# The last projection of a two-block sequence model: pairs of output tiles as 2x2 block products with seven multiplications

## The chip, the core and the metric

The kernel runs on one core of one Trainium2 chip. The metric is the device time of one execution in microseconds (us). The engines are named as in the profile: PE (TensorE, matmuls), PEld (its weight loads), DVE (VectorE), ACT (ScalarE), POOL (GpSimd) and SP (SyncE). POOL and SP do little but issue DMAs here.

## The reference, cut to what matters

Two blocks run one after the other on a sequence of 512 positions with 2048 features. Only the very last step is touched by the change:

```python
def second_block(x, norm_g, w_in, q_norm_g, k_norm_g, rel_bias, w_out):
    ...
        mixed = jnp.concatenate([merge_heads(ya) * jax.nn.silu(ga),
                                 merge_heads(yb) * jax.nn.silu(gb)], axis=-1)
        x = x + jnp.einsum('bse,ed->bsd', mixed, w_out[layer])
    return x
```

`mixed` is 512 x 2048 and `w_out` is 2048 x 2048, all in 32-bit floats. `x` is the normalised result of the first block.

## The kernel before, in words

Activations lie transposed: a tile has 128 features as partitions and the 512 positions as columns. `KT` is 16, so `mixed` is 16 such tiles in the tensor `big`. Every 32-bit operand of a large product is cut into a high part (rounded to the format that PE takes at its fast rate) and a low part (what is left), and a product is the sum of three: high by high, high by low, low by high. The high parts of the activations are in `act_hi`, the low parts in `act_lo`.

The weights come in units. A unit is one output tile: 16 blocks of 128x128, 1 MB, in one of two slots `raw[0]`, `raw[1]`. The last projection is the units `U_O2` (140) to `U_END` (156), 16 of them. What happens for a unit:

- SP loads it into its slot (`loads`, L289) as soon as `hi` and `lo` tell that the unit that lay there was cut.
- ACT makes the high part `w_hi` in four pieces of 512 columns (`hi`, L457 to L463), after the product two units earlier (`unit`).
- DVE makes the low part `w_lo` in four pieces of 512 columns (`lo`, L920 to L925).
- PE (`gemm`, L1630; its matmuls are all recorded at L1619) runs 16 x 3 matmuls of 512 columns into one of two PSUM banks, `gemm0` and `gemm1`, and then increments `unit`.
- DVE (`out_tile`, L1589) makes `X2`, the residual tile times a column of parameters times `R1` (L1597), and adds the PSUM bank to it (L1601), which increments `evac`.
- POOL stores the sum and loads the next residual tile (L441 to L445).

`projection(U_O2, ...)` (L2016) runs the 16 units in order. Its first unit starts while DVE and ACT still cut the last tiles of `mixed` (`operand_hi` L908, `operand_lo` L1577). An engine executes its instructions in program order, so an instruction that waits on a semaphore holds up everything behind it on the same engine; this holds for the order in which DVE, ACT and SP come to their work. Semaphores count up; `wait_ge` waits until one has reached a value.

## Time and profile before

| | us |
|---|---|
| median of 3 runs | 1891.58 |
| the runs | 1891.37, 1891.58, 1894.61 |
| the profiled execution's own time | 1891.41 |
| its span (first to last instruction) | 1889.9 |
| granted clock of PE, mean | 1.0 (2.4 GHz) |

The page of the profile gives busy time by engine, the span in 40 slices, the chain of work that ended last, and groups of instructions by line. The trace behind it can be asked for every instruction of a stretch in order of time, for who waited for whom, for the DMAs with their time from issue to landing, and for the busy time of stretches. A matmul's recorded length includes the way through the array; how fast matmuls follow each other is read from their starts.

### The profile page before, as it was taken

To read this page: it belongs to the slowest core of one execution; us is meant where nothing else is said; L and a number is where in the kernel's file an instruction comes from. 1 tells how busy PE (TensorE), PEld (TensorE's weight loads), DVE (VectorE), ACT (ScalarE), POOL (GpSimd) and SP (SyncE) were. 2 spreads that over 40 slices of the span, in tenths; PEclk is the share of its full clock that TensorE was granted. 3 is DMA by queue.
4 is the path that set the end of the run, shared out by engine and by line. 5 is a ranking of instruction groups with operands and counts; after the bars stand their busy time and mean duration, and the time that the engine had idled before them with its cause. 6 is when DMAs were issued, how large, how long until landed. Compare 5 with 4: busy or idle time off the path is not lost.

```text
span 1889.9 us, 26855 instructions
## 1 busy us (share of the span) xinstructions
PE 1874.8 (99%) x8848; PEld 1556.6 (82%) x8848; DVE 1202.9 (64%) x2246; ACT 838.4 (44%) x1645; POOL 112.1 (6%) x172
## 2 busy tenths in 40 slices
PE   9999999999999999999999999999999999999999
PEld 7788888888888888888888888888888888888887
DVE  6564687788777865734467575757575757576333
ACT  5653455454454544523344343434343434344111
POOL 0100011101111010001000000000000000000100
PEclk9999999999999999999999999999999999999999
DMA  8722333233332322344333434343434343433441
GB/s 329 288 100 72 84 111 101 100 89 100 100 98 102 90 88 101 121 146 144 141 121 110 153 113 149 111 148 110 146 114 141 118 138 122 136 119 130 147 153 67
DMA packets 67666, 238.64 MB, mean 126 GB/s; under 512 B 8352, under 2 KB 32544, under 8 KB 47136
## 3 DMA queue, kind: packets, MB, share of 16 engines
q1 hardware_dynamic: 57744, 202.40, 30.9%
q0 software_dynamic: 9728, 35.49, 6.8%
q8 instruction: 29, 0.48, 0.1%
q14 instruction: 21, 0.17, 0.0%
q10 hardware_dynamic: 144, 0.10, 0.0%
HBM read 211.32 MB, written 26.64 MB: 126 GB/s over the span
## 4 chain that ended last, share of the span: by engine, by line
PE 87%; DVE 8%; issue 2%; DMA 2%; ACT 1%; DVEq 0%; SPq 0%; POOL 0%; ACTq 0%
PE gemm L1619 75%; PE pb L1619 12%; DVE scratch L1135 1%; DVE w_lo L925 1%; DMA scratch<-in_w_ab 1%; DVE act_lo L934 1%; PE pb L1622 0%; DVE scratch L1127 0%; DMA raw<-in_w 0%; DMA way_w<-scratch 0%; DVE scratch L1133 0%; DVE scratch L1286 0%; ACT w_hi L463 0%; DVE scratch L1285 0%; DVE turn_t L1223 0%
## 5 line engine op out<-in xcount | busy, mean ns | idle before, releaser
L1619 PE MATMUL gemm<-act_hi,w_hi 128*128 128x512 f32 x2304 | 918.0, 398 | 0.2 <-DVE act_lo L934 0.2
L1619 PE MATMUL gemm<-act_lo,w_hi 128*128 128x512 f32 x2320 | 902.9, 389 | 1.6 <-DVE w_lo L925 1.6
L1619 PE MATMUL gemm<-act_hi,w_lo 128*128 128x512 f32 x2304 | 899.3, 390 | 0.0
L1619 PEld LDWEIGHTS gemm<-act_hi,w_lo 128*128 128x128 f32 x2304 | 432.4, 188 | 93.1
L1619 PEld LDWEIGHTS gemm<-act_lo,w_hi 128*128 128x128 f32 x2320 | 436.5, 188 | 85.9 <-ACT w_hi L463 1.9
L463 ACT ACTIVATE w_hi<-raw 128x512 fp32r<-128x512 f32 x616 | 337.1, 619 | 378.5 <-PE gemm L1619 357.3
L1619 PEld LDWEIGHTS gemm<-act_hi,w_hi 128*128 128x128 f32 x2304 | 433.3, 188 | 83.2 <-issue 0.8
L925 DVE TENSOR_TENSOR w_lo<-raw,w_hi 128x512 fp32r<-128x512 f32 x624 | 398.7, 694 | 152.2 <-ACT w_hi L463 146.0
L1619 PEld LDWEIGHTS pb<-scratch 128*128 128x128 f32 x932 | 135.4, 192 | 33.5 <-issue 8.1
L1619 PE MATMUL pb<-scratch 128*128 128x128 f32 (+3 forms) x932 | 141.9, 279 | 7.2 <-DVE scratch L1288 5.1
L1474 DVE SCALAR_TENSOR_TENSOR scratch<-gemm,scratch 128x512 f32<-128x512 f32 x24 | 16.6, 691 | 93.6 <-PE gemm L1619 93.6
L403 POOL TENSOR_TENSOR scratch<-scratch,cst 128x256 f32<-128x256 f32 x56 | 47.4, 852 | 416.3 <-DVE scratch L1199 242.1
L470 ACT ACTIVATE scratch<-scratch 128x512 f32<-128x512 f32 x56 | 35.2, 628 | 80.3 <-DVE scratch L1136 46.9
L1135 DVE SCALAR_TENSOR_TENSOR scratch<-scratch,par 128x511 f32<-128x511 f32 (+2 forms) x72 | 54.0, 750 | 9.7 <-DVE scratch L1133 2.5
L797 ACT ACTIVATE scratch<-big 128x512 f32 (+1 forms) x16 | 10.1, 632 | 108.7 <-DVE big L1388 108.7
L482 ACT ACTIVATE scratch<-pb,eps 128x512 f32<-128x512 f32 x41 | 28.1, 685 | 60.9 <-PE pb L1619 60.9
L1388 DVE TENSOR_TENSOR big<-gemm,scratch 128x512 f32 (+1 forms) x16 | 11.0, 687 | 69.2 <-PE gemm L1619 69.2
L659 ACT ACTIVATE scratch<-pb 128x128 f32<-128x128 f32 x40 | 11.0, 276 | 77.9 <-PE pb L1619 77.9
L1446 DVE TENSOR_TENSOR w_lo_t<-scratch,w_hi_t 128x640 fp32r<-128x640 f32 x30 | 23.4, 821 | 31.4 <-ACT w_hi_t L833 31.4
L436 POOL DMA_DIRECT2D scratch<-in_rel x7 | 3.8, 538 | 637.1 <-DVE scratch L1537 637.1
L833 ACT ACTIVATE w_hi_t<-scratch 128x640 fp32r<-128x640 f32 x30 | 20.5, 731 | 47.0 <-DMA scratch<-way_w 47.0
L472 ACT ACTIVATE scratch<-scratch 128x512 f32<-128x512 f32 x56 | 35.4, 632 | 1.8
(301 smaller groups left out, 1662.5 us busy)
## 6 DMA issues: line engine op xcount, KB each, us to landing
raw<-in_w SPq DMA_DIRECT2D x154, 1024.0 KB, 4.8
way_w<-scratch SPq DMA_DIRECT2D x15, 640.0 KB, 5.1
scratch<-way_w SPq DMA_DIRECT2D x60, 160.0 KB, 3.2
scratch<-in_rows_in POOLq DMA_DIRECT2D x6, 1024.0 KB, 8.3
scratch<-way_v SPq DMA_DIRECT2D x96, 64.0 KB, 1.9
big<-in_xT POOLq DMA_DIRECT2D x4, 1024.0 KB, 9.5
...
```

The lines of the kernel that those rows point to most:

```text
L403: nc.gpsimd.tensor_tensor(v3(blk(ML, NB * (k % 2), 2)), pair(AT, 0), C[f"level{k}"].rearrange("p (c t) -> p c t", c=1).broadcast_to([P, 2, ...
L463: A(w_hi[slot][:, c], raw[slot][:, c], ACT.Copy).then_inc(sem["hi"], 1)
L470: st.then(A(E, SS, ACT.Exp, scale=-1.0))
L472: A(E, E, ACT.Exp, scale=-1.0).then_inc(sem[done], 1)
L482: st.then(A(dst, src, ACT.Ln, bias=eps[:, 0:1], scale=scale))
L833: A(in_order(WBH, SLOTS)[:, s], by_row(WB, SLOTS)[:, s], ACT.Copy).then_inc(sem["a_wh"], 1)
L925: V.tensor_tensor(w_lo[slot][:, c], raw[slot][:, c], w_hi[slot][:, c].bitcast(F32), ALU.subtract)\
L934: V.tensor_tensor(act_lo[:, t], big[:, t], act_hi[:, t].bitcast(F32), ALU.subtract).then_inc(sem["act_lo"], 1)
L1135: st.then(V.scalar_tensor_tensor(Y[:, 3 - k:], SS[:, :S - 3 + k], tap(k), Y[:, 3 - k:], ALU.mult, ALU.add))
L1446: V.tensor_tensor(in_order(WBL, SLOTS)[:, s], by_row(WB, SLOTS)[:, s], in_order(WBH, SLOTS)[:, s].bitcast(F32), ALU.subtract).then_inc(sem ...
L1474: V.scalar_tensor_tensor(dst, bank[slot(j)][:, :], SCALE if j == 0 else 1.0, R12, ALU.mult, ALU.mult)\
L1619: return nc.tensor.matmul(out, a, b, start=start, stop=stop, skip_group_check=skip)
```

## The change

The units `U_O2` and `U_O2 + 1` (the first pair of output tiles) stay as they are. Each later pair of tiles, `g` = 1 to 7, is computed as a 2x2 block product by seven multiplications (Strassen's scheme in Winograd's form) over 12 of the 16 k-tiles, and plainly over the other four (`REST`: k-tiles 6, 14, 7, 15).

- The operand blocks: the weights of two output tiles by two groups of six k-tiles (`A11`, `A12`, `A21`, `A22`, 768 columns each), and the activations of the same two groups by the two halves of the 512 positions (`B11` to `B22`, six tiles by 256 columns).
- Nine products for a pair, in PE's order `M1 M6 M5 M7 M2 M3 R1 M4 R2`. An `M` is 6 x 3 matmuls of 256 columns; an `R` (the four other k-tiles of one output tile) is 4 x 3 matmuls of 512 columns.
- Four sums of the activation blocks, made once (`tops_sums`, 6 x 256 columns each), and their high and low parts (`tops_hi` on ACT, `tops_lo` on DVE).
- Four sums of the weight blocks for each pair on DVE (`w_sum`, 768 columns each), then high parts on ACT (`pair_hi`) and low parts on DVE (`pair_lo`), 768 columns for an `M` and 512 for an `R`. The nine parts go through five places in `w_hi` and `w_lo`.
- Inside a pair results are read from PSUM between products: `M1` is copied by ACT (`first_product`), DVE adds to it after `M6`, `M5` and `M7` (`after_m6`, `after_m5`, `after_m7`, 256 columns each), and the sums go into the residual tiles (`first_base`, `second_base`). `c_s` and `c_mid` count these; PE waits for them before it writes those halves of the banks again. `out_base` and `out_done` are what L1597 and L1601 were.
- The weights of a pair are loaded in six pieces by SP (`pair_load`), each as soon as the last reader of its place is done.
- The weights of these 14 units are put in the order of the blocks beforehand, on the host (`paired`).
- Some semaphores elsewhere are joined into one (`dn_turn`, `v_turn` and `w_turn` into `turn`, `a_vtok` and `b_vtok` into `v_lo`, and so on); the waits on them stay at the same places with other numbers. The three weight buffers become one tensor each, cut into the same two slots.

The core of the diff:

```diff
+SK = 6
+HALF = S // 2
+PAIRS = KT // 2
+REST = [6, 14, 7, 15]
+SLOT_OF = [0, 1, 2, 3, 4, 0, 1, 2, 3]
+A11, A21, R1W, A22, A12, R2W = (slice(o, o + n) for o, n in (
+    (0, WB_COLS), (WB_COLS, WB_COLS), (2 * WB_COLS, len(REST) * P),
+    (KT * P, WB_COLS), (KT * P + WB_COLS, WB_COLS), (KT * P + 2 * WB_COLS, len(REST) * P)))
+M1P, M6P, M5P, M7P, M2P, M3P, R1P, M4P, R2P = range(9)
+NP = 9
...
+        SOURCE = [raw_t[:, A11], raw_t[:, A11], Z, raw_t[:, A21], raw_t[:, A12], Z, raw_t[:, R1W], raw_t[:, A22], raw_t[:, R2W]]
...
+            for g in range(2, PAIRS):
+                sp.wait_ge(sem["p_sum"], 4 * g - 4)
+                for n, j in ((0, M6P), (2, M7P), (1, M2P), (4, R1P), (3, M4P), (5, R2P)):
+                    sp.wait_ge(sem["lo"], NP * g + (j + 1 - NP + HI0))
+                    pair_load(g, n)
...
+            with pool.Fori(1, PAIRS) as g:
                 for s in range(2):
-                    pool.wait_ge(sem["evac"], 2 * i + (U_O2 + s + 1))
-                    pool.dma_start(outT[2 * i + s], blk(OUTS, NB * s, NB)).then_inc(sem[f"o2_st{s}"], 16)
-                    pool.dma_start(blk(XIN, NB * s, NB), x1_dram[2 * i + s + 2]).then_inc(sem[f"o2_x{s}"], 16)
+                    pool.wait_ge(sem["o2_xf"], 2 * g + (s - 1))
+                    pool.dma_start(blk(XIN2, NB * s, NB), x1_dram[2 * g + s]).then_inc(sem[f"o2_x{s}"], 16)
+                for s in range(2):
+                    pool.wait_ge(sem["evac"], 2 * g + (U_O2 - 1 + s))
+                    pool.dma_start(outT[2 * g + (s - 2)], blk(OUTS, NB * s, NB)).then_inc(sem[f"o2_st{s}"], 16)
...
+            def tops_hi(i):
+                n = T_HI[i]
+                act.wait_ge(sem["t_dve"], 4 if i else 3)
+                A(t_hi(n), t_raw(n), ACT.Copy).then_inc(sem["t_hi"], 1)
+            def pair_hi(g, j):
+                if j in (M1P, M2P, M4P, R1P, R2P):
+                    n = {M1P: 0, M2P: 1, M4P: 3, R1P: 4, R2P: 5}[j]
+                    act.wait_ge(sem[f"piece_in{n}"], piece_at(g))
+                else:
+                    act.wait_ge(sem["p_sum"], 4 * g + ({M5P: SUM1, M6P: SUM2, M7P: SUM3, M3P: SUM4}[j] - 3))
+                if j >= 5:
+                    act.wait_ge(sem["unit"], NP * g + (j - 4 + U_PAIR))
+                elif not isinstance(g, int):
+                    act.wait_ge(sem["unit"], NP * g + ((j + 6 if j < 4 else 5) - NP + U_PAIR))
+                else:
+                    act.wait_ge(sem["unit"], U_O2 + 1 if j < 2 else U_O2 + 2)
+                A(w_slot(w_hi_all, j), SOURCE[j], ACT.Copy).then_inc(sem["hi"], 1)
+            def first_product(g):
+                act.wait_ge(sem["unit"], NP * g + (M1P + 1 + U_PAIR))
+                A(M1S, bank[0][:, 0:HALF], ACT.Copy).then_inc(sem["c_s"], 1)
...
-            with act.Fori(0, KT // 2 - 1) as i:
-                for j in range(2):
-                    u0 = U_O2 + j
-                    hi(2 * i + u0 + 2, u0 % 2)
+            tops_hi(0)
+            tops_hi(1)
+            tops_hi(2)
+            pair_hi(1, M1P)
+            pair_hi(1, M6P)
+            tops_hi(3)
+            pair_hi(1, M5P)
+            pair_hi(1, M7P)
+            first_product(1)
+            for j in range(4, NP):
+                pair_hi(1, j)
+            with act.Fori(2, PAIRS) as g:
+                for j in range(5):
+                    pair_hi(g, j)
+                pair_tail(g)
...
+            def tops_sums():
+                V.tensor_tensor(B12, B12, B11, ALU.subtract).then_inc(sem["t_dve"], 1)
+                dve.wait_ge(sem["t_dve"], 1)
+                V.tensor_tensor(t_raw(T_SECOND), B22, B12, ALU.subtract).then_inc(sem["t_dve"], 1)
+                dve.wait_ge(sem["t_dve"], 2)
+                V.tensor_tensor(t_raw(T_THIRD), t_raw(T_SECOND), B11, ALU.subtract).then_inc(sem["t_dve"], 1)
+                V.tensor_tensor(t_raw(T_FOURTH), B21, t_raw(T_SECOND), ALU.subtract).then_inc(sem["t_dve"], 1)
+            def tops_lo(i):
+                n = T_HI[i]
...
+            def w_sum(g, n):
+                if n == SUM1:
+                    dve.wait_ge(sem["piece_in2"], piece_at(g))
+                    dve.wait_ge(sem["piece_in3"], piece_at(g))
+                    if not isinstance(g, int):
+                        dve.wait_ge(sem["lo"], NP * g + (M3P + 1 - NP + HI0))
+                    ins = V.tensor_tensor(Z, raw_t[:, A21], raw_t[:, A22], ALU.add)
+                elif n == SUM3:
+                    dve.wait_ge(sem["piece_in0"], piece_at(g))
+                    dve.wait_ge(sem["p_sum"], 4 * g - 3)
+                    ins = V.tensor_tensor(raw_t[:, A21], raw_t[:, A11], raw_t[:, A21], ALU.subtract)
+                elif n == SUM2:
+                    dve.wait_ge(sem["lo"], NP * g + (M1P + 1 + HI0))
+                    dve.wait_ge(sem["p_sum"], 4 * g - 2)
+                    ins = V.tensor_tensor(raw_t[:, A11], Z, raw_t[:, A11], ALU.subtract)
+                else:
+                    dve.wait_ge(sem["piece_in1"], piece_at(g))
+                    dve.wait_ge(sem["lo"], NP * g + (M5P + 1 + HI0))
+                    dve.wait_ge(sem["p_sum"], 4 * g - 1)
+                    ins = V.tensor_tensor(Z, raw_t[:, A12], raw_t[:, A11], ALU.subtract)
+                ins.then_inc(sem["p_sum"], 1)
+            def pair_lo(g, j):
+                dve.wait_ge(sem["hi"], NP * g + (j + 1 + HI0))
+                V.tensor_tensor(w_slot(w_lo_all, j), SOURCE[j], w_slot(w_hi_all, j).bitcast(F32), ALU.subtract).then_inc(sem["lo"], 1)
...
+            def out_base(g, s):
+                if not isinstance(g, int) or g:
+                    dve.wait_ge(sem["evac"], 2 * g + (U_O2 - 1 + s))
+                dve.wait_ge(sem[f"o2_x{s}"], 16 * g + 16)
+                V.scalar_tensor_tensor(X2[s], blk(XIN2, NB * s, NB), par[:, bass.ds(2 * g + (s + C_FIN), 1)], R1, ALU.mult, ALU.mult)\
                     .then_inc(sem["o2_xf"], 1)
...
+            def out_done(g, s):
+                dve.wait_ge(sem["unit"], NP * g + ((R2P if s else R1P) + 1 + U_PAIR))
+                dve.wait_ge(sem["c_mid"], 5 * g + (0 if s else -1))
+                V.tensor_tensor(blk(OUTS, NB * s, NB), bank[s][:, :], X2[s], ALU.add).then_inc(sem["evac"], 1)
+            def after_m6(g):
+                dve.wait_ge(sem["unit"], NP * g + (M6P + 1 + U_PAIR))
+                dve.wait_ge(sem["c_s"], g)
+                V.tensor_tensor(U2, M1S, bank[1][:, 0:HALF], ALU.add).then_inc(sem["c_mid"], 1)
+            def after_m5(g):
+                dve.wait_ge(sem["unit"], NP * g + (M5P + 1 + U_PAIR))
+                dve.wait_ge(sem["c_mid"], 5 * g - 4)
+                V.tensor_tensor(YX[:, HALF:S], U2, bank[0][:, HALF:S], ALU.add).then_inc(sem["c_mid"], 1)
+            def after_m7(g):
+                dve.wait_ge(sem["unit"], NP * g + (M7P + 1 + U_PAIR))
+                V.tensor_tensor(YX[:, 0:HALF], M1S, bank[1][:, HALF:S], ALU.add).then_inc(sem["c_mid"], 1)
+            def first_base(g):
+                dve.wait_ge(sem["o2_xf"], 2 * g + 2)
+                V.tensor_tensor(X2[0][:, HALF:S], X2[0][:, HALF:S], U2, ALU.add).then_inc(sem["c_mid"], 1)
+            def second_base(g):
+                dve.wait_ge(sem["c_mid"], 5 * g - 2)
+                V.tensor_tensor(X2[1], X2[1], YX, ALU.add).then_inc(sem["c_mid"], 1)
+            def pair_next(g):
+                w_sum(g, SUM1)
+                w_sum(g, SUM3)
+                pair_lo(g, M1P)
+                for s in range(2):
+                    dve.wait_ge(sem[f"o2_st{s}"], 16 * g - 16)
+                    out_done(g - 1, s)
+                    if s == 0:
+                        w_sum(g, SUM2)
+                    pair_lo(g, 1 + 2 * s)
+                    pair_lo(g, 2 + 2 * s)
+                    if s == 0:
+                        w_sum(g, SUM4)
+                    out_base(g, s)
+                pair_lo(g, M3P)
+                after_m6(g)
+                pair_lo(g, R1P)
+                after_m5(g)
+                pair_lo(g, M4P)
+                after_m7(g)
+                first_base(g)
+                pair_lo(g, R2P)
+                second_base(g)
+            tops_sums()
+            for s in range(2):
+                out_base(0, s)
+            tops_lo(0)
+            w_sum(1, SUM1)
+            w_sum(1, SUM3)
+            unit_out(0)
+            pair_lo(1, M1P)
+            w_sum(1, SUM2)
+            pair_lo(1, M6P)
+            tops_lo(1)
+            tops_lo(2)
+            unit_out(1)
+            pair_lo(1, M5P)
+            pair_lo(1, M7P)
+            w_sum(1, SUM4)
+            after_m6(1)
+            pair_lo(1, M2P)
+            pair_lo(1, M3P)
+            after_m5(1)
+            out_base(1, 0)
+            pair_lo(1, R1P)
+            after_m7(1)
+            out_base(1, 1)
+            tops_lo(3)
+            first_base(1)
+            pair_lo(1, M4P)
+            second_base(1)
+            pair_lo(1, R2P)
+            with dve.Fori(2, PAIRS) as g:
+                pair_next(g)
+            for s in range(2):
+                dve.wait_ge(sem[f"o2_st{s}"], 16 * (PAIRS - 1))
+                out_done(PAIRS - 1, s)
...
+            def product(g, j, out, start=False):
+                pe.wait_ge(sem["hi"], NP * g + (j + 1 + HI0))
+                pe.wait_ge(sem["lo"], NP * g + (j + 1 + HI0))
+                wh, wl = w_slot(w_hi_all, j), w_slot(w_lo_all, j)
+                for t, (xh, xl) in enumerate(X_PARTS[j]):
+                    mm(out, blk(wh, t), xh, start and t == 0, False, skip=True)
+                    mm(out, blk(wh, t), xl, False, False, skip=True)
+                    ins = mm(out, blk(wl, t), xh, False, False, skip=True)
+                ins.then_inc(sem["unit"], 1)
+            def pair_products(g, first=False):
...
+                pe.wait_ge(sem["evac"], 2 * g + (U_O2 - 1))
+                product(g, M1P, c11, True)
+                pe.wait_ge(sem["evac"], 2 * g + U_O2)
+                sums(1)
+                product(g, M6P, c21, True)
+                pe.wait_ge(sem["c_s"], g)
+                sums(2)
+                product(g, M5P, c12)
+                pe.wait_ge(sem["c_mid"], 5 * g - 4)
+                sums(3)
+                product(g, M7P, c22)
+                pe.wait_ge(sem["c_mid"], 5 * g - 3)
+                product(g, M2P, c11)
+                product(g, M3P, c12)
+                product(g, R1P, a[:, :])
+                pe.wait_ge(sem["c_mid"], 5 * g - 2)
+                sums(4)
+                product(g, M4P, c21)
+                product(g, R2P, b[:, :])
+            gemm(U_O2, 0, before=4 * KT)
+            gemm(U_O2 + 1, 1)
+            pair_products(1, True)
+            with pe.Fori(2, PAIRS) as g:
+                pair_products(g)
```

## Rows read from the trace of the kernel before

**Rows 1.** Page, the head and part 1: span, and busy time of each engine.

```profile
span 1889.9 us, 26855 instructions
...
PE 1874.8 (99%) x8848; PEld 1556.6 (82%) x8848; DVE 1202.9 (64%) x2246; ACT 838.4 (44%) x1645; POOL 112.1 (6%) x172
```

**Rows 2.** Chain that ended last, in order of time: start, length, what.

```profile
1712.47 174.17 PE gemm L1619 x768
...
1886.73 0.69 DVE scratch L1601
```

**Rows 3.** Windows, three units: length, busy PE PEld DVE ACT POOL, clock, DMA.

```profile
1712.59:1723.27 10.68, 10.68 (x49) 8.82 (x48) 9.66 (x17) 6.51 (x12) 1.06 (x2) 1.00 0.17 51
1723.27:1734.15 10.88, 10.88 (x50) 9.01 (x49) 3.85 (x6) 2.20 (x4) 1.08 (x2) 1.00 0.67 241
1734.15:1745.03 10.88, 10.88 (x50) 9.01 (x49) 3.85 (x6) 2.20 (x4) 1.08 (x2) 1.00 0.40 145
```

**Rows 4.** Timeline, PE, narrow matmuls near 1681 us: start, length.

```profile
1680.88 0.28 PE L1619 MATMUL pb<-w_lo_t,vtok_t 128*128 128x256 f32 x1
1681.00 0.34 PE L1619 MATMUL pb<-w_hi_t,vtok_t 128*128 128x256 f32 x2
```

**Rows 5.** Timeline, PE, alternating widths near 12 us.

```profile
11.36 0.40 PE L1619 MATMUL pb<-act_lo,w_hi 128*128 128x512 f32 x1
11.60 0.28 PE L1619 MATMUL pb<-act_lo,w_lo 128*128 128x256 f32 x1
...
13.48 0.40 PE L1619 MATMUL gemm<-act_lo,w_hi 128*128 128x512 f32 x1
```

**Rows 6.** Timeline, PE, 64-column matmuls near 298 us.

```profile
297.76 1.00 PE L1619 MATMUL pb<-scratch 128*128 128x64 f32 x8
298.57 0.48 PE L1619 MATMUL gemm<-act_hi,w_hi 128*128 128x512 f32 x1
```

**Rows 7.** Lines by form, DVE: busy, mean ns of one.

```profile
L925 DVE TENSOR_TENSOR w_lo<-raw,w_hi 128x512 fp32r<-128x512 f32 x624 | 398.7, 694 | 152.2 <-ACT w_hi L463 146.0 <-ACT w_hi L495 5.4
L1446 DVE TENSOR_TENSOR w_lo_t<-scratch,w_hi_t 128x640 fp32r<-128x640 f32 x30 | 23.4, 821 | 31.4 <-ACT w_hi_t L833 31.4
...
L1160 DVE SCALAR_TENSOR_TENSOR scratch<-scratch 128x256 f32<-128x256 f32 x16 | 6.8, 425 | 14.0 <-ACT scratch L483 14.0
...
L1095 DVE TENSOR_TENSOR scratch<-scratch,small 128x1024 f32<-128x1024 f32 x4 | 4.9, 1224 | 0.1
```

**Rows 8.** Lines by form, ACT: busy, mean ns of one.

```profile
L463 ACT ACTIVATE w_hi<-raw 128x512 fp32r<-128x512 f32 x616 | 337.1, 619 | 378.5 <-PE gemm L1619 357.3 <-DMA raw<-in_w 18.2 <-PE pb L1619 2.7
...
L521 ACT ACTIVATE scratch<-scratch 128x2048 f32<-128x2048 f32 x6 | 11.4, 1903 | 0.0
```

**Rows 9.** Timeline, DVE, ACT and SP, around the first unit's end.

```profile
1721.08 1.28 DVE L925 TENSOR_TENSOR w_lo<-raw,w_hi 128x512 fp32r<-128x512 f32 x2
...
1722.43 15.71 SPq L263 DMA_DIRECT2D raw<-in_w  x3
...
1723.46 2.20 ACT L463 ACTIVATE w_hi<-raw 128x512 fp32r<-128x512 f32 x4 [3.61 <-PE gemm L1619]
...
1724.13 2.50 DVE L925 TENSOR_TENSOR w_lo<-raw,w_hi 128x512 fp32r<-128x512 f32 x4 [1.77 <-ACT w_hi L463]
...
1726.54 0.74 DVE L1597 SCALAR_TENSOR_TENSOR scratch<-scratch,par 128x512 f32<-128x512 f32 x1
...
1727.32 0.69 DVE L1601 TENSOR_TENSOR scratch<-gemm,scratch 128x512 f32<-128x512 f32 x1
```

**Rows 10.** DMA issues: KB of each, median us to landing.

```profile
raw<-in_w SPq DMA_DIRECT2D x154, 1024.0 KB, 4.8
...
scratch<-way_w SPq DMA_DIRECT2D x60, 160.0 KB, 3.2
```

**Rows 11.** Timeline and windows: the last matmul, the granted clock after.

```profile
1886.24 0.39 PE L1619 MATMUL gemm<-act_hi,w_lo 128*128 128x512 f32 x1
...
1889.00:1889.85 0.85, 0.00 (x0) 0.00 (x0) 0.00 (x0) 0.00 (x0) 0.00 (x0) 0.94 0.02 5
```

More of the change, by code:

```diff
@@ L42 @@
 M1 = XA + DN
+SK = 6
+HALF = S // 2
+PAIRS = KT // 2
+REST = [6, 14, 7, 15]
+WB_COLS = SK * P
+SLOT_OF = [0, 1, 2, 3, 4, 0, 1, 2, 3]
+A11, A21, R1W, A22, A12, R2W = (slice(o, o + n) for o, n in (
+    (0, WB_COLS), (WB_COLS, WB_COLS), (2 * WB_COLS, len(REST) * P),
+    (KT * P, WB_COLS), (KT * P + WB_COLS, WB_COLS), (KT * P + 2 * WB_COLS, len(REST) * P)))
+PIECES = [A11, A12, A21, A22, R1W, R2W]
+M1P, M6P, M5P, M7P, M2P, M3P, R1P, M4P, R2P = range(9)
+NP = 9
+HI0 = 4 * (U_O2 + 2) - NP
+U_PAIR = U_O2 + 2 - NP
+SUM1, SUM3, SUM2, SUM4 = range(4)
+T_FIRST, T_SECOND, T_THIRD, T_FOURTH = 3, 0, 1, 2
+T_HI = [T_SECOND, T_FIRST, T_THIRD, T_FOURTH]
 VALUES_AT = 12
@@ L333, in _, with pair_load @@
                 one_load(u + 5)
-                sp.wait_ge(sem["v_turn"], 2 * h + 2)
+                sp.wait_ge(sem["turn"], 2 * DN + 4 * h + 3)
                 regroup(VRAW, VTURN, way_v, 2 * DN + 4 * h + 3, "vb_in")
+                if h == DN - 1:
+                    break
                 one_load(u + 6)
-                if h < DN - 1:
-                    sp.wait_ge(sem["w_turn"], 2 * h + 2)
-                    regroup(WB, SPB, way_w, 2 * DN + 4 * h + 4, "bp_in")
+                sp.wait_ge(sem["turn"], 2 * DN + 4 * h + 4)
+                regroup(WB, SPB, way_w, 2 * DN + 4 * h + 4, "bp_in")
                 one_load(u + 7)
-            loads(U_O2 + 4, U_END)
+            def pair_load(g, n):
+                c = PIECES[n]
+                half = c.start // (KT * P)
+                src = w[2 * g + U_O2 + half][:, c.start - half * KT * P:c.stop - half * KT * P]
+                sp.dma_start(raw_t[:, c], src).then_inc(sem[f"piece_in{n}"], 16)
+            for half, pieces in ((0, (0, 2, 4)), (1, (3, 1, 5))):
+                sp.wait_ge(sem["hi"], 4 * (U_O2 + 1 + half))
+                sp.wait_ge(sem["lo"], 4 * (U_O2 + 1 + half))
+                for n in pieces:
+                    pair_load(1, n)
+            for g in range(2, PAIRS):
[3 more added lines that the diff above has]
+                    pair_load(g, n)
             sp.wait_ge(sem["evac"], U_O2 + KT)
@@ new lines, in unit_out @@
+            def unit_out(s):
+                dve.wait_ge(sem["o2_xf"], s + 1)
+                dve.wait_ge(sem["unit"], U_O2 + s + 1)
+                V.tensor_tensor(blk(OUTS, NB * s, NB), bank[s][:, :], X2[s], ALU.add).then_inc(sem["evac"], 1)
+            def out_done(g, s):
+                dve.wait_ge(sem["unit"], NP * g + ((R2P if s else R1P) + 1 + U_PAIR))
+                dve.wait_ge(sem["c_mid"], 5 * g + (0 if s else -1))
+                V.tensor_tensor(blk(OUTS, NB * s, NB), bank[s][:, :], X2[s], ALU.add).then_inc(sem["evac"], 1)
@@ L2014, in _, with tile_parts, sum_parts @@
             d2_head(DN - 1, True, True)
-            projection(U_O2, 4 * KT, KT // 2, False)
+            def tile_parts(k, half):
+                t = slice(k * S + half * HALF, k * S + (half + 1) * HALF)
+                return act_hi[:, t], act_lo[:, t]
+            def sum_parts(n, k):
+                at = [(part, low) for part, low in t_lo(n) if part.start <= k < part.stop][0]
+                return t_hi(n)[:, k], at[1][:, k - at[0].start]
+            X_PARTS = {
+                M1P: [tile_parts(k, 0) for k in range(SK)], M5P: [sum_parts(T_FIRST, k) for k in range(SK)],
+                M2P: [tile_parts(k + KT // 2, 0) for k in range(SK)], M3P: [tile_parts(k + KT // 2, 1) for k in range(SK)],
+                M6P: [sum_parts(T_SECOND, k) for k in range(SK)], M7P: [sum_parts(T_THIRD, k) for k in range(SK)],
+                M4P: [sum_parts(T_FOURTH, k) for k in range(SK)],
+                R1P: [(act_hi[:, k * S:(k + 1) * S], act_lo[:, k * S:(k + 1) * S]) for k in REST]}
@@ L2056, in interleave, with paired @@
         return np.stack(t, axis=1).reshape(-1, P, KT * P)
+    def paired(t):
+        k = t.reshape(-1, 2, P, KT, P)
+        a, b = list(range(SK)), list(range(KT // 2, KT // 2 + SK))
+        first = np.concatenate([k[:, 0][:, :, a], k[:, 1][:, :, a], k[:, 0][:, :, REST]], axis=2)
+        second = np.concatenate([k[:, 1][:, :, b], k[:, 0][:, :, b], k[:, 1][:, :, REST]], axis=2)
+        return np.stack([first, second], axis=1).reshape(-1, P, KT * P)
     by_rows = gv_.reshape(KT, P, gm)[X_ORDER].reshape(GM, KT // GM, P, gm).transpose(0, 2, 1, 3).reshape(GM, P, KT * P)
```

151 lines of the change are left out of this document (84 added, 67 removed).

## Prediction

> **What bounds the kernel now.** I read the page's head first: PE is busy 1874.8 of 1889.9 us, DVE 64%, ACT 44% [rows 1]. Then the chain that ended last: from 1712.47 us it is one run of 768 matmuls in 174.17 us, then the last addition of 0.69 us [rows 2]. 174.17 / 768 is 0.2268 us from one 512-column matmul to the next, and a unit of 48 takes 10.88 us [rows 3]: nothing holds PE up in the last projection. The two other views are read for what the change needs: a window shows DVE busy 9.66 of 10.68 us beside the first unit, and only 3.85 of 10.88 beside the later ones [rows 3]. So there is DVE time to spend later, but not at the start, and the seven-multiplication pairs spend it first at the start. What counts after the first pair of units is (a) the pace of 256-column matmuls and (b) whether DVE has each operand and each free bank in time.
>
> **PE's own work.** Before, a pair is 96 matmuls x 0.2267 = 21.76 us. After, it is 7 x 18 = 126 of 256 columns and 24 of 512. In the last row of narrow matmuls of one kind, starts are 0.12 apart (1680.88, 1681.00 [rows 4]). Where 512 and 256 alternate, six pairs take 13.48 - 11.36 = 2.12 us, 0.353 a pair, so 0.126 for the 256 if the 512 keeps 0.227; the 512 there takes 0.24 itself (11.36 to 11.60), which leaves 0.113 to 0.12 [rows 5]. The lower bound is the pace at which weights alone follow: eight 64-column matmuls in 0.81 us, which is 0.108 for seven if the first follows at half of that [rows 6]. I take 0.118, nearest to the row of like matmuls, and keep 0.108 and 0.126. Then an M product is 18 x 0.118 = 2.12 us, an R is 12 x 0.2267 = 2.72 us, and a pair 7 x 2.12 + 2 x 2.72 = 20.31 us, plus 0.02 for the two changes of width. Seven pairs save 7 x 1.43 = 10.0 us if PE never waits.
>
> Rows 4 show 0.12 for 256 columns. The Trainium skill (TensorE: Matmul & The Clock Gate, section "Back-to-back issue gap") gives N/2.4 + 2.5 ns for a single matmul, 109 ns at 256, and adds that with a weight load before each matmul the spacing is set by both and the formula counts too little at small N; that is a rival below.
>
> **DVE and ACT prices.** DVE: 512 columns 0.69, 640 columns 0.82, 1024 columns 1.22, 256 columns 0.42 us [rows 7]; by their slope (estimates) 0.95 for 768 and 1.75 for 1536. ACT: 0.62 for 512, 1.90 for 2048 [rows 8], so (estimates) 0.83 for 768 and 1.48 for 1536. Four queued DVE pieces take 2.50, so the next starts 0.09 before the former ends; one that needs the former's result starts 0.04 after it (1727.28 to 1727.32); from ACT to DVE it is 0.05 (1724.08 to 1724.13) [rows 9], from a last matmul's end to DVE 0.10 (1886.63 to 1886.73) [rows 2, 11]. A matmul's recorded end lies 0.16 behind the next one's start (0.39 - 0.227, 0.28 - 0.118) [rows 4, 11].
>
> **The start, step by step.** DVE ends its last low part of unit 141 at 1722.36 [rows 9]; nothing before is moved. PE would be free for pair 1 at 1734.15 [rows 3].
> - `tops_sums`: 4 x 1.75, three of them after one another: to 1729.3. Two `out_base` of 0.74: to 1730.6. ACT cuts the second sum from 1727.7 to 1729.2, so `tops_lo(0)` runs on at once: to 1732.2. SUM1, SUM3: to 1734.1. `unit_out(0)`: 1734.7. Low part of M1: 1735.6. **PE starts M1 at 1735.7 instead of 1734.15: 1.6 us lost.**
> - SUM2 to 1736.6; ACT's high part of M6 needs it, to 1737.5; its low part on DVE to 1738.5. Then `tops_lo(1)`, `tops_lo(2)` to 1741.9, and only behind them `unit_out(1)`, to 1742.5. M6 is the first to write bank `gemm1` and waits for that `evac`. M1 ends at 1737.85, **M6 starts at 1742.6: 4.8 us lost.**
> - From here PE runs on: M5 1744.75, M7 1746.9, M2 1749.0, M3 1751.1, R1 1753.25, M4 1756.0, R2 1758.1, end 1760.8. Each DVE step behind them is in time by 1 us or more. But `after_m7` starts at 1749.3, and behind it are `out_base(1,1)`, `tops_lo(3)` of 1.75 and `first_base` before the low part of M4, which ends at 1753.2. SP orders `A22` of pair 2 only then. Its 384 KB lie between 160 KB (3.2 us) and 1024 KB (4.8 us) [rows 10]: I take 3.5, landing 1756.7. SUM1, SUM3 and the low part of M1 put `out_done(1,0)` at 1759.4. From there to M6 of pair 2 it is: 0.60 to SUM2, 0.95, ACT 0.83 with 0.05 on both sides, 0.86, low M5 0.95 + 0.04, SUM4 0.86, `out_base` 0.66, `out_done` 0.69, PE 0.1: 6.7 us, so 1766.1. PE wanted M6 at 1760.8 + 2.1. **3.2 us lost.**
>
> **The later pairs.** DVE has 11 operations of 768 columns at 0.86 apart, 7 of 512 at 0.62 and 4 of 256 at 0.33: 15.1 of 20.3 us. ACT has 7.3 us. `A22` is ordered about 8.6 us into a pair, lands at 12.1, and `out_done` wants the queue at 16.0; SUM1, SUM3, low M1 end at 15.1 (M1's high part waits for M3's end at 13.2): 1 us of room. The 6.7 us above run from R1's end (0.26 behind M4's start), against M4 + R2 + M1 = 6.96: room under 0.1 us. So I charge nothing, with 0 to 0.9 a pair as bounds (0.1 more for each of its nine links). SP has six issues a pair instead of two and nothing behind them but the next ones; POOL's loads of a residual tile come a pair ahead and its stores have a pair's time. The tail (last addition, store) and the joined semaphores cost nothing: same waits, same places.
>
> **The clock.** The granted clock was 1.0 (2.4 GHz) throughout; it fell after the last matmul: PE's last one ended at 1886.63, and the mean of 1889.00 to 1889.85 is 0.94 [rows 11], so for some 0.1 us it stood at 1.2 GHz, about 3.1 us after PE stopped. The wait of 4.8 us before M6 is longer. If the clock falls there, M6 runs at half: at most 2.1 us more for that product; if not, 0. I take 1.0.
>
> **Sum.** -10.0 + 1.6 + 4.8 + 3.2 + 1.0 = +0.6 us on the profiled execution's 1891.41 us (0.17 under the median of the runs): **1892.0 us**. A measurement of this kernel can tell about 0.2%, 3.8 us, from no change.
>
> **Rivals.**
> - *The 256-column matmuls keep 0.126.* Each weight load would then hold its matmul back in a long row of them, which before has in rows of three only. For it: the alternating stretch [rows 5]. Against: 0.12 in a row [rows 4]. From M6 of pair 1 on there are 792 such matmuls on the path, 8 ns each: +6.3, 1898.3. Slower by 0.2% from 0.122 on.
> - *DVE's chain from R1 to M6 binds in every pair.* 0.1 more per link is 0.9 a pair, six times: +5.4, 1897.4. For it: room of under 0.1 us. Against: the latencies in rows 9 are from the same engines with the same waits.
> - *The start is covered.* If DVE has `unit_out(1)` and the low parts when PE asks, the 9.6 us and the 1.0 fall away: 1881.4. For it: DVE idles 7 of 11 us beside the later units [rows 3]. Against: its queue, counted above, holds 20 us from 1722.3 to 1742.5, and PE asks after 12.
> - *256 columns at 0.109.* Then the DVE chain binds: a pair is 5 x 1.96 + 2.72 + 6.96 = 19.5, five of them 0.85 less each, and 1.5 less in the first and last: 1886.2. The Trainium skill's formula for a single matmul (TensorE: Matmul & The Clock Gate, "Back-to-back issue gap") would give this pace; no run here shows it yet. For it: the 0.108 of rows 6. Against: rows 4.
>
> **How the numbers follow.** Forecast 0.58 (0.117 to 0.122 for the pace, 0 to 2.1 for the clock, 1 us for the landing: 1890 to 1896; of it 0.53 within 0.2%, 0.05 slower). Slow matmuls 0.10, slower. DVE chain 0.12, of it 0.10 slower, 0.02 same. Covered start 0.13, faster. Fast matmuls 0.07, of it 0.05 faster. Sums: faster 0.18, same 0.57, slower 0.25. The range reaches to the slow matmuls and to the fast ones, 1886.0 to 1898.5, and leaves out the covered start and the far end of two slow ones.
>
> **What would show it.** Two waits of PE after the second unit, 1.6 us before M1 and 4.8 us before M6, the second ended by the DVE addition of `unit_out(1)`; a third of 3 us before M6 of pair 2; then no waits, 20.3 us a pair, starts of 256-column matmuls 0.118 apart; a granted clock under 1.0 right after 1742 us if it falls. Wrong: a pair over 20.7 us without waits (pace), waits before M6 in every pair (DVE chain), or no waits at the start.

## The result, and the profile after

| | before | after |
|---|---|---|
| median, us (6 runs each) | 1892.32 | 1899.89 |
| lowest and highest | 1890.42, 1894.61 | 1897.70, 1900.80 |
| the profiled execution's own time | 1891.41 | 1897.70 |
| its span | 1889.9 | 1896.2 |
| granted clock of PE, mean | 1.0 | 0.997 |

The ratio is 1.0039, with a 95% interval of 1.0029 to 1.0050: the changed kernel is slower, by 0.4%. The forecast was 1892.0 us, "within 0.2%" the likeliest; 1899.89 lies above the end of the range, 1898.5.

The page's head and part 1 of the kernel after, to hold against [rows 1]:

```profile
span 1896.2 us, 27892 instructions
...
PE 1872.2 (99%) x9226; PEld 1571.8 (83%) x9226; DVE 1274.8 (67%) x2325; ACT 864.0 (46%) x1663; POOL 112.4 (6%) x172
```

PE has 378 more matmuls and is busy 2.6 us less, yet the span is 6.3 us longer. So it waits, which it did not do before. The timeline of PE in the kernel after has these three waits in the first two block pairs (start, length, what; in brackets the idle time before it and what ended it):

```profile
1734.60 0.36 PE L1864 MATMUL gemm<-act_hi,w_hi 128*128 128x256 f32 x1 [1.52 <-DVE w_lo L1590]
1741.38 0.50 PE L1864 MATMUL gemm<-tops,w_hi 128*128 128x256 f32 x2 [4.39 <-DVE scratch L1765]
1766.95 0.76 PE L1864 MATMUL gemm<-tops,w_hi 128*128 128x256 f32 x2 [3.24 <-DVE scratch L1771]
```

The first is M1 of pair 1, behind the low part of its weights; the second M6 of pair 1, behind `unit_out(1)` (L1765); the third M6 of pair 2, behind `out_done(1, 1)` (L1771). The chain that ended last, from there to the end (start, length, what), where before had one unbroken run of matmuls [rows 2]:

```profile
1766.95 23.43 PE gemm L1864 x150
...
1790.49 20.83 PE gemm L1864 x150
...
1811.43 20.82 PE gemm L1864 x150
...
1832.36 20.83 PE gemm L1864 x150
...
1853.31 20.82 PE gemm L1864 x150
...
1874.24 18.68 PE gemm L1864 x132
```

From M6 to M6 it is 20.94 us in each later pair (1790.49 to 1811.43, and so on), and 23.54 in pair 2. Two stretches of the granted clock, right behind the second and the third wait (window: length, busy PE with its instructions, clock, DMA):

```profile
1742.20:1745.50 3.30, 3.30 (x18) 0.50 0.30 112
1766.10:1772.80 6.70, 5.85 (x27) 0.50 0.81 245
```

PE works there at 1.2 GHz, half of what it had throughout before.

### The profile page after: what moved, and what is told of

The parts are those of the page before. It is cut to its first block and busy times, and to the rows that moved or that the text cites. A ratio compares the mean times of both kernels' runs of the same rounds, so it can differ in the third digit from the quotient of the medians.

```text
span 1896.2 us, 27892 instructions
## 1 busy us (share of the span) xinstructions
PE 1872.2 (99%) x9226; PEld 1571.8 (83%) x9226; DVE 1274.8 (67%) x2325; ACT 864.0 (46%) x1663; POOL 112.4 (6%) x172
## 5 line engine op out<-in xcount | busy, mean ns | idle before, releaser
L1864 PE MATMUL gemm<-act_hi,w_hi 128*128 128x512 f32 (+1 forms) x2262 | 888.5, 393 | 1.7 <-DVE w_lo L1590 1.5
L1864 PE MATMUL gemm<-act_lo,w_hi 128*128 128x512 f32 (+1 forms) x2278 | 873.4, 384 | 0.0
L1864 PE MATMUL gemm<-act_hi,w_lo 128*128 128x512 f32 (+1 forms) x2262 | 869.5, 384 | 0.0
L539 ACT ACTIVATE w_hi<-raw 128x512 fp32r<-128x512 f32 x560 | 306.4, 619 | 261.1 <-PE gemm L1864 242.4
L1044 DVE TENSOR_TENSOR w_lo<-raw,w_hi 128x512 fp32r<-128x512 f32 x568 | 363.8, 695 | 60.7 <-ACT w_hi L539 54.2
L921 ACT ACTIVATE w_hi<-raw 128x768 fp32r<-128x768 f32 (+1 forms) x49 | 37.7, 782 | 91.8 <-PE gemm L1864 69.6
L546 ACT ACTIVATE scratch<-scratch 128x512 f32<-128x512 f32 x56 | 35.1, 628 | 80.5 <-DVE scratch L1255 46.9
L1864 PE MATMUL gemm<-tops,w_hi 128*128 128x256 f32 x252 | 49.4, 296 | 8.2 <-DVE scratch L1765 4.4
L1864 PEld LDWEIGHTS gemm<-tops,w_hi 128*128 128x128 f32 x252 | 41.8, 202 | 10.0 <-DVE scratch L1765 4.6
L1590 DVE TENSOR_TENSOR w_lo<-raw,w_hi 128x768 fp32r<-128x768 f32 (+1 forms) x49 | 42.5, 877 | 9.8 <-ACT w_hi L921 9.6
```

The lines of the kernel that those rows point to most:

```text
L539: A(w_hi[slot][:, c], raw[slot][:, c], ACT.Copy).then_inc(sem["hi"], 1)
L546: st.then(A(E, SS, ACT.Exp, scale=-1.0))
L921: A(w_slot(w_hi_all, j), SOURCE[j], ACT.Copy).then_inc(sem["hi"], 1)
L1044: V.tensor_tensor(w_lo[slot][:, c], raw[slot][:, c], w_hi[slot][:, c].bitcast(F32), ALU.subtract)\
L1590: V.tensor_tensor(w_slot(w_lo_all, j), SOURCE[j], w_slot(w_hi_all, j).bitcast(F32), ALU.subtract).then_inc(sem["lo"], 1)
L1864: return nc.tensor.matmul(out, a, b, start=start, stop=stop, skip_group_check=skip)
```

## The experiments

The time ahead of the change differs from run to run by some us (the last matmul of the second plain unit starts between 1732.69 and 1736.94 us), though PE's work there is the same. So runs are compared by one measure, read from the timeline of PE: from the start of the second plain unit's last matmul to the start of the kernel's last matmul. Before it is 152.32 us (1733.92 to 1886.24), after it is 159.84 (1732.69 to 1892.53): 7.52 more, where the medians differ by 7.57. The measure comes from one traced execution of each kernel. A wait is given as the time from one spacing (0.12 us) behind the last matmul's start to the next start; the idle time in brackets is some 0.16 us shorter, since a recorded matmul ends that much behind the next one's start.

The theory after the result (theory 1 in the expectations of the first four runs): PE's work is 20.60 us a pair at 0.120 for 256 columns; the low clock behind two waits costs some 4.2; DVE's chain to M6 costs some 0.3 in each of five later pairs. Its rivals stand in each expectation. The diffs show the lines that matter, cut at "...".

**1. Keep PE busy in the two long waits.** 18 and 13 matmuls of 512 columns into a bank that nothing reads. Nothing comes sooner by it; only the clock can change.

```diff
                 product(g, M1P, c11, True)
+                for _ in range(fill):
+                    mm(pb[0][:, :], act_hi[:, 0:P], act_hi[:, 0:S])
                 pe.wait_ge(sem["evac"], 2 * g + U_O2)
...
+            pair_products(1, True, 18)
+            pair_products(2, False, 13)
```

> The changed kernel with PE kept busy in its two long waits: 18 matmuls of 512 columns into a bank that nobody reads, between M1 and M6 of pair 1, and 13 between M1 and M6 of pair 2 (4.1 and 2.9 us at 0.227 each, both shorter than the waits of 4.6 and 3.4 us). Measure: from the last matmul of the second plain unit to the last matmul of the kernel, 159.8 us in the changed kernel. Theory 1 (the two falls of the granted clock cost 1.7 and 2.7 us beyond the waits): M6 starts as late as before, the clock stays at 1.0, M6 and M5 of pair 1 take 2.16 us each, and the measure falls by 4.3 us to 155.5. Theory 2 (the slow matmuls after the waits have another cause, such as operands that are late): M6 and M5 stay as slow, and the measure stays within 0.5 us of 159.8.

The windows of PE over the two waits and the product behind each:

```profile
1737.98:1742.60 4.62, 4.39 (x21) 1.00 0.00 0
1742.60:1747.00 4.40, 4.35 (x36) 1.00 0.38 97
1763.20:1766.30 3.10, 3.10 (x16) 1.00 0.20 39
1766.30:1770.60 4.30, 4.30 (x37) 1.00 0.78 259
```

The clock stays at 1.00, M6 of pair 1 still starts 8.67 us after the second unit's last matmul (8.69 in the kernel after), and the measure falls by 4.60, to 155.24. Of it 4.2 are the matmuls behind the two waits: from M6 of pair 1 to the end of M1 of pair 2 it is 20.69 instead of 22.17 us, and from M6 of pair 2 to that of pair 3 20.86 instead of 23.54. The other 0.4 is the third wait, 2.97 instead of 3.40, as `A22` landed 2.9 us after its order in this run and 3.4 in the kernel after. So with the waits nearly the same, what they cost on top was the clock.

**2. `out_base` behind the last addition.** In the loop the two `out_base` go behind both `out_done`; they are not needed there so soon.

```diff
                         w_sum(g, SUM4)
-                    out_base(g, s)
+                for s in range(2):
+                    out_base(g, s)
                 pair_lo(g, M3P)
```

> The changed kernel with out_base of the first tile moved on DVE, in the loop over pairs 2 to 7, from before out_done of the second tile to behind it. Theory 1 (the DVE chain from the end of R1 to M6 ends the short wait before M6 in each pair): 0.66 us off the chain takes the whole 0.34 us a pair away, M6 to M6 falls from 20.93 to 20.6 us, and M6 of pair 2 comes 0.66 us sooner; the measure falls by 5 x 0.34 + 0.66 = 2.4 us to 157.4. Theory 2 (a pair costs PE this time by itself, by its waits or by the change of width): M6 to M6 stays at 20.93 us, the measure falls by 0.7 us at most.

The timeline of PE at M6 of pairs 3 and 4, and the chain from 1790 us (the last matmuls ahead of M6 of pair 3) to the end:

```profile
1790.78 0.40 PE L1865 MATMUL gemm<-tops,w_hi 128*128 128x256 f32 x2
...
1811.38 0.40 PE L1865 MATMUL gemm<-tops,w_hi 128*128 128x256 f32 x2
```

```profile
1789.98 101.82 PE gemm L1865 x740
```

No wait is left from pair 3 on; M6 follows M6 by 20.60 us, which is PE's own work. So DVE's chain was what held the later pairs, and 20.60 is the price of a pair. The measure is 157.19, 2.65 less where 2.4 was expected, but only the later pairs' part of it (5 x 0.34) came as expected. M6 of pair 2 started 0.15 us later and not 0.66 sooner: behind the same second wait (4.56 us) the slow clock cost 2.62 us here and 1.57 in the kernel after, while the third wait was 2.52 instead of 3.40 and the slow clock behind it cost 1.55 instead of 2.67.

**3. `A22` ordered sooner.** `tops_lo(3)` goes behind the low part of M4, whose end lets SP order `A22` of the next pair.

```diff
-            tops_lo(3)
             first_base(1)
             pair_lo(1, M4P)
+            tops_lo(3)
```

> The changed kernel with tops_lo(3) moved on DVE from before first_base and the low part of M4 of pair 1 to behind them, so that A22 of pair 2 is ordered 1.7 us sooner. Theory 1 (the 3.4 us before M6 of pair 2 hang on the landing of A22 and what follows it on DVE): that wait falls to 1.7 us, the clock does not fall in it, and the measure falls by 1.7 + 2.7 = 4.4 us to 155.4. Theory 2 (the wait is DVE's own backlog from the start, and the transfer is hidden behind it): the wait stays at 3.4 us and the measure at 159.8.

SUM1 of pair 2 in DVE's timeline, first after, then this run:

```profile
1757.20 0.96 DVE L1571 TENSOR_TENSOR cst<-raw 128x768 f32<-128x768 f32 x1 [2.41 <-DMA raw<-in_w]
```

```profile
1755.36 0.95 DVE L1590 TENSOR_TENSOR w_lo<-raw,w_hi 128x768 fp32r<-128x768 f32 x1
...
1760.53 0.96 DVE L1571 TENSOR_TENSOR cst<-raw 128x768 f32<-128x768 f32 x1 [1.36 <-DMA raw<-in_w]
```

The order came 1.5 us sooner against the second unit's end, but `A22` took longer to land, 4.0 us instead of 3.4 from issue. M6 of pair 2 waited 2.48 instead of 3.40 us, and the clock fell all the same (0.50 over the 3.30 us behind it). The measure is 157.75, 2.1 less where 4.4 was expected: 0.9 is the shorter wait and 1.2 a shorter stretch of the slow clock (M6 to M6 is 22.36 instead of 23.54 us). The order is part of that wait, its landing the other part.

**4. The bank first.** `unit_out(1)` goes ahead of `tops_lo(1)` and `tops_lo(2)`.

```diff
+            unit_out(1)
             tops_lo(1)
+            pair_lo(1, M5P)
             tops_lo(2)
-            unit_out(1)
-            pair_lo(1, M5P)
             pair_lo(1, M7P)
```

> The changed kernel with unit_out(1) moved on DVE ahead of tops_lo(1) and tops_lo(2) (and the low part of M5 between these two). Theory 1 (the wait before M6 of pair 1 hangs on the bank that unit_out(1) frees): it falls from 4.6 to 1.3 us, the clock does not fall there; PE then waits some 0.4 us before M5 and 1.5 us before M7, because DVE has as much to do as before; M7 of pair 1 starts 3 us sooner, and the measure falls by 3 to 156.8. Theory 2 (M6 waits for its operands, not for the bank): the wait stays over 4 us.

PE's timeline, the waits that came in place of the one of 4.39, and that of pair 2:

```profile
1739.90 0.51 PE L1864 MATMUL gemm<-tops,w_hi 128*128 128x256 f32 x2 [0.99 <-DVE scratch L1765]
1742.59 0.47 PE L1864 MATMUL gemm<-parts,w_hi 128*128 128x256 f32 x2 [0.27 <-DVE w_lo L1590]
1746.24 0.50 PE L1864 MATMUL gemm<-tops,w_hi 128*128 128x256 f32 x2 [1.26 <-DVE scratch L1777]
1766.69 0.47 PE L1864 MATMUL gemm<-tops,w_hi 128*128 128x256 f32 x2 [3.70 <-DVE scratch L1771]
```

The wait is cut into three short ones and the clock stays at 1.00 over the 12.10 us behind the first of them; DVE's work is the same. The measure is 156.51, 3.33 less, by order alone. Pair 2 still pays: its wait is 3.86 us and the clock falls behind it (0.50 over 3.20 us), though for a shorter stretch; M6 to M6 is 22.41 instead of 23.54 us, which is 1.1 of the 3.33.

**5. Two plain pairs ahead.** The first two pairs stay plain, so DVE makes the operand sums beside 43.5 us of plain work instead of 21.8, and six pairs are block products; with the edit of experiment 2. The orders of DVE, ACT and SP are moved to match; of the edit PE's part is shown.

```diff
             gemm(U_O2 + 1, 1)
+            gemm(U_O2 + 2, 0)
+            gemm(U_O2 + 3, 1)
             pair_products(1, True)
-            with pe.Fori(2, PAIRS) as g:
+            with pe.Fori(2, NPAIR) as g:
```

> Two plain pairs instead of one ahead of the block products (six pairs of those instead of seven), and out_base of the first tile behind out_done of the second, as in a2_bases_late. DVE then has 22 us more to make the sums of the activation blocks before PE asks for them. Theory 1 (the change lost its time to the late start on DVE, the clock that fell in the waits, and the short wait in each pair; its pairs are worth 21.76 - 20.60 = 1.16 us each): no wait of PE over 0.5 us after the second unit, clock 1.0 to the end, M6 to M6 20.6 us, and from the last matmul of the second unit to the last matmul 152.3 - 7.0 = 145.4 us; the time is 7 us or 0.37 percent under before. Theory 2 (waits of this kind come back at the first block pair wherever it is put, since each pair's DVE work is too much at the change-over): 3 to 5 us of waits stay, the measure is over 148.5 us, and the time within 0.2 percent of before.

All waits at the first block pair are gone. One is left, of 2.96 us before M6 of the second; DVE's timeline shows from where:

```profile
1766.89 0.95 DVE L1596 TENSOR_TENSOR w_lo<-raw,w_hi 128x768 fp32r<-128x768 f32 x1
...
1773.22 0.96 DVE L1577 TENSOR_TENSOR cst<-raw 128x768 f32<-128x768 f32 x1 [4.18 <-DMA raw<-in_w]
```

```profile
1782.31 0.36 PE L1879 MATMUL gemm<-tops,w_hi 128*128 128x256 f32 x1 [2.80 <-DVE scratch L1779]
```

The low part of M4 ends at 1767.84, SP orders `A22` at 1767.87, and it lands 5.2 us later. The clock stays at 1.00 to the last matmul in this execution. The measure is 148.39; the time is 1888.15 us (11 runs), ratio 0.9979 (0.9970 to 0.9988). Faster than before, but of the 6.9 us that PE's work alone would save (21.76 + 6 x 20.60 = 145.4 instead of 152.32) 3.0 are still missing, all in this one wait for the landing of a load.

**6. 192 columns instead of 256.** What sets 0.120: the columns, or the weight load ahead of each matmul? The kernel leaves out a quarter of the columns of each `M`; weights, the waits in the program and DVE's work are the same.

```diff
                 for t, (xh, xl) in enumerate(X_PARTS[j]):
+                    if j not in (R1P, R2P):
+                        xh, xl, out = xh[:, 0:192], xl[:, 0:192], out[:, 0:192]
```

> The changed kernel with the matmuls of the seven M products cut to 192 of their 256 columns (a quarter of each block is left out; weights, waits and DVE work are the same). Measured is the distance from one of these matmuls to the next. Theory 1 (columns set the pace: 0.0133 us and 0.417 ns for each column, which gives the 0.2267 at 512 and the 0.120 at 256): 0.093 us. Theory 2 (at 256 columns the weight load already sets it, or nearly): 0.108 us or more.

PE's timeline, the first and the last of seven in a row:

```profile
1798.54 0.27 PE L1864 MATMUL gemm<-act_hi,w_hi 128*128 128x192 f32 x1
...
1799.21 0.27 PE L1864 MATMUL gemm<-act_hi,w_hi 128*128 128x192 f32 x1
```

Six spacings in 0.67 us, 0.112 each. From 512 columns (0.2267) to 256 (0.120) it is 0.1067 for 256 columns, and if the columns alone set the pace, 64 columns fewer save 0.027 and give 0.093. They save 0.008. So there is a floor of 0.11 a matmul, and 256 columns stand 0.008 above it. The 64-column matmuls of [rows 6] stand on the same floor: their starts, read one by one, are 0.11 apart (297.93 to 298.37 in four steps). That the floor is the weight load is what the expectation supposed; no run took the loads away.

**7. The low part of M4 still sooner.** As experiment 5, but in the first block pair the low parts go ahead of the additions that are not urgent, and `out_base` is made sooner.

```diff
             w_sum(1, SUM4)
-            after_m6(1)
             pair_lo(1, M2P)
+            after_m6(1)
             pair_lo(1, M3P)
+            out_base(1 + G0, 0)
             after_m5(1)
-            out_base(1 + G0, 0)
+            out_base(1 + G0, 1)
             pair_lo(1, R1P)
-            after_m7(1)
-            out_base(1 + G0, 1)
-            first_base(1)
             pair_lo(1, M4P)
-            second_base(1)
+            after_m7(1)
+            first_base(1)
             pair_lo(1, R2P)
+            second_base(1)
```

> b1_two_plain with DVE's order inside the first block pair changed: the low part of M4 directly behind that of R1 (before after_m7 and first_base), and the two out_base earlier, so that A22 of the second block pair is ordered some 2 us sooner and some 2 us behind the loads of residual tiles instead of 0.6 us behind them. In b1_two_plain one wait of 3.0 us was left, before M6 of the second block pair; A22 there landed 5.3 us after its order (3.6 us in the changed kernel). Theory 1 (that wait hangs on the order time of A22 and on its sharing the queues with the residual loads): A22 lands in 4 us, the wait falls under 0.5 us, the measure from 148.4 to 145.6 us, and the time is 6.5 us (0.35 percent) under before. Theory 2 (the wait is DVE's own chain at the change-over): it stays over 2 us and the measure over 147.5 us.

```profile
1774.85 0.96 DVE L1577 TENSOR_TENSOR cst<-raw 128x768 f32<-128x768 f32 x1 [4.95 <-DMA raw<-in_w]
```

```profile
1783.95 0.55 PE L1879 MATMUL gemm<-tops,w_hi 128*128 128x256 f32 x1 [2.23 <-DVE scratch L1779]
```

It missed: `A22` was ordered at 1768.06, 31.24 us behind the second unit's last matmul instead of 33.26 in experiment 5, but landed 6.6 us after that, the slowest of all. Of the 2.0 us by which it was ordered sooner, SUM1 got 0.6 (38.03 us behind that matmul instead of 38.61). M6 of the second block pair waited 2.39 us instead of 2.96, and yet the clock fell behind this shorter wait (0.51 over 3.50 us), which cost 1.56 us. So the measure is 149.32, 0.9 more than in experiment 5, though M6 started 0.6 us sooner. The time is 1888.64 us (11 runs), ratio 0.9980 (0.9971 to 0.9989): nothing gained over experiment 5. In POOL's timeline the two loads of residual tiles stand 1.99 and 0.80 us ahead of that order (2.82 and 0.66 in experiment 5):

```profile
1766.07 0.54 POOL L523 DMA_DIRECT2D scratch<-x  x1 [5.04 <-DVE scratch L1764]
1767.26 0.54 POOL L523 DMA_DIRECT2D scratch<-x  x1 [0.65 <-DVE scratch L1764]
```

**8. The loads apart.** As experiment 7, and POOL orders the residual tiles of a block pair only behind SUM1 of that pair, for which `A22` has to be there.

```diff
+                if not isinstance(g, int):
+                    pool.wait_ge(sem["p_sum"], 4 * g - (4 * G0 + 3))
                 for s in range(2):
                     pool.wait_ge(sem["o2_xf"], 2 * g + (s - 1))
                     pool.dma_start(blk(XIN2, NB * s, NB), x1_dram[2 * g + s])
...
```

> b3_order with one more wait on POOL: the two residual tiles of a pair are loaded only after SUM1 of that pair's weights, that is after A22 has landed, so that these loads no longer share the queues with it. In b3_order A22 of the second block pair was ordered at 1768.06 us, 0.8 and 2.0 us behind the two residual loads, and was used 6.8 us later; in b1_two_plain 0.7 and 2.8 us behind them, 5.3 us later; in the changed kernel 2.2 and 4.4 us behind them, 3.6 us later. Theory 1 (the landing of A22 hangs on what is in the queues beside it): 3.2 to 4 us from order to use, no wait of PE over 0.5 us, clock 1.0 to the end, the measure (from the last matmul of the second unit to the last matmul; 149.3 in b3_order, 152.3 before) 145.4 us, and the time 7 us or 0.37 percent under before. Theory 2 (A22's landing is slow for another reason, such as the pieces of weights ordered before it on the same queue): 5 us or more stay, and a wait over 1.5 us.

POOL's loads now come behind SUM1; DVE's and POOL's timelines, then the chain that ended last and PE's window from the second unit's end on:

```profile
1770.90 0.96 DVE L1583 TENSOR_TENSOR cst<-raw 128x768 f32<-128x768 f32 x1 [2.66 <-DMA raw<-in_w]
```

```profile
1772.64 1.19 POOL L525 DMA_DIRECT2D scratch<-x  x2 [13.26 <-DVE cst L1583]
```

```profile
1713.71 167.38 PE gemm L1885 x1092
```

```profile
1735.20:1880.00 144.80, 144.80 (x994) 1.00 0.40 128
```

`A22` lands 4.3 us after its order, no wait of PE is over 0.1 us, and the clock is 1.00. The measure is 145.52 where 145.4 was expected. The time is 1885.87 us (5 runs) against 1892.57 before, ratio 0.9962 (0.9949 to 0.9976). This version beats both kernels: by the measure the scheme gains 6.8 us (152.32 - 145.52) where DVE has time for its operands, and loses all of it where it hasn't.

## Why the prediction was wrong

The terms of the prediction's sum and what the traces show of each, in us:

| step | predicted | measured | from |
|---|---|---|---|
| seven pairs without waits | -10.0 | -8.1 | 7 x (21.76 - 20.60), experiment 2 |
| wait before M1 | 1.6 | 1.7 | 1734.60 - (1732.69 + 0.23) |
| wait before M6 of pair 1 | 4.8 | 4.55 | 1741.38 - (1736.70 + 0.13), the last matmul of M1 and one spacing |
| wait before M6 of pair 2 | 3.2 | 3.4 | 1766.95 - (1763.43 + 0.12), the same |
| clock | 1.0 | 4.2 | M6 to the end of the next M1: (22.17 - 20.60) + (23.27 - 20.60) |
| later pairs | 0 | 1.6 | waits before M6: 0.27, then 4 x (20.94 - 20.60) |
| sum | +0.6 | +7.4 | measure: 159.84 - 152.32 = 7.5 |

*Right: the two waits of pair 1.* 6.4 us were foretold and 6.25 came, each ended by the instruction that was named. DVE's timeline up to the addition that frees bank `gemm1` (L1765), for which the hand count from [rows 7] and [rows 9] gave 1742.5 (the trace is 1.2 us earlier throughout, as the second unit ended 1.2 earlier):

```profile
1737.23 1.22 DVE L1561 TENSOR_TENSOR parts<-big,parts 128x1024 fp32r<-128x1024 f32 x1
1738.37 0.68 DVE L1561 TENSOR_TENSOR tops_rest<-big,parts 128x512 fp32r<-128x512 f32 x1
1738.97 1.75 DVE L1561 TENSOR_TENSOR tops<-scratch,tops 128x1536 fp32r<-128x1536 f32 x1
1740.64 0.68 DVE L1765 TENSOR_TENSOR scratch<-gemm,scratch 128x512 f32<-128x512 f32 x1
1741.24 0.95 DVE L1590 TENSOR_TENSOR w_lo<-cst,w_hi 128x768 fp32r<-128x768 f32 x1
```

3.4 us of low parts, `tops_lo(1)` and `tops_lo(2)` (1737.23 to 1740.64), stand ahead of an addition of 0.68 for which PE waits.

*Wrong, the largest: the clock (3.2 of the 6.9 us between +0.6 and +7.5).* The step that failed is "at most 2.1 us more for that product": it charged one wait, the longest, and took it that the clock is back when the product ends. Behind that wait, the second, the bound held: 22.17 - 20.60 = 1.57 us. But the clock fell behind the third wait too, which had no term though it was foretold at 3.2 us, longer than the 3.1 that the prediction had read from [rows 11]. There it stayed low over 5.85 us of matmuls, more than one product, and cost 23.27 - 20.60 = 2.67 us. The only row that the bound had was of the kernel's end [rows 11], where no work follows; it shows that the clock falls, not how long it stays low with work behind it, and experiment 2 shows that even behind the same second wait this is not one number (2.62 us). Experiment 1 showed the cause: with the clock kept up, 4.2 us came back behind nearly the same waits.

*Wrong: the pace (1.9).* 0.118 was taken and 0.120 came. [rows 4] has one spacing, printed as 0.12, and cannot tell the two apart. The runs show that 256 columns fewer than 512 save 0.2267 - 0.120 = 0.1067 us, which is 256 periods of 2.4 GHz. 0.002 on 882 matmuls is 1.8 us. The lower bound of 0.108 was too low: it put the step from the last 64-column matmul to the wider one behind it (0.08) among the others, which are 0.11 (experiment 6). The rival of 0.109 falls with all this.

The single-matmul formula of the Trainium skill (TensorE: Matmul & The Clock Gate, "Back-to-back issue gap") counts 0.011 too little at 256 columns and as much too little at 512, where the Trainium skill has it count too much; its remark that the weight load has its share in the spacing at small widths fits the floor of experiment 6, and no run here shows it.

*Wrong: later pairs at nothing (1.6).* DVE's timeline from `out_done(g - 1, 0)` (L1771, behind R1) to `out_done(g - 1, 1)` in a late pair, which is the chain that the prediction had at 6.7 us:

```profile
1846.28 0.69 DVE L1771 TENSOR_TENSOR scratch<-gemm,scratch 128x512 f32<-128x512 f32 x1 [1.00 <-PE gemm L1864]
1846.88 0.95 DVE L1579 TENSOR_TENSOR raw<-cst,raw 128x768 f32<-128x768 f32 x1
1848.82 0.96 DVE L1590 TENSOR_TENSOR w_lo<-raw,w_hi 128x768 fp32r<-128x768 f32 x1 [0.99 <-ACT w_hi L921]
1849.70 0.95 DVE L1590 TENSOR_TENSOR w_lo<-cst,w_hi 128x768 fp32r<-128x768 f32 x1
1850.84 0.96 DVE L1584 TENSOR_TENSOR cst<-raw 128x768 f32<-128x768 f32 x1 [0.19 <-DVE w_lo L1590]
1851.72 0.74 DVE L1758 SCALAR_TENSOR_TENSOR scratch<-scratch,par 128x512 f32<-128x512 f32 x1
1852.38 0.68 DVE L1771 TENSOR_TENSOR scratch<-gemm,scratch 128x512 f32<-128x512 f32 x1
```

M6 follows at 1853.31: 7.03 us. The operations cost what was counted; three links cost more: 0.19 instead of 0.04 before SUM4, 0.11 instead of 0.05 before ACT, 0.24 instead of 0.10 from the addition to PE. The chain of waits shows the 0.19 as steps of DVE's own queue: two further waits, L1582 and L1583, come behind the one that blocks (here in pair 2: start, length, what).

```profile
1764.31 0.03 issue
1764.34 0.02 DVEq L1582
1764.36 0.05 issue
1764.41 0.04 DVEq L1583
1764.45 0.04 issue
1764.49 0.07 DVE cst L1584
```

So the step that failed is the price of nothing for a chain with "room under 0.1 us": a link could only cost more or nothing, and nothing was the lowest end of its range and not its middle. The rival that had it (five or six pairs, 0.9 each) had the place right and the size too large.

*Right by luck: the third wait.* Its size came out within 0.2, by a landing of 3.5 us for `A22`, chosen between two other sizes (3.4 in the kernel after). The prediction did not ask what was ordered ahead of the load. Where the orders ahead were the same (experiments 1, 2, 4 and 6) it landed in 2.9 to 3.3 us; in experiments 3, 5, 7 and 8, where they were not, in 4.0 to 6.6.
